# Two chained transformer blocks in one kernel, with and without the extra TensorE products in its waits

## What was changed

The helper that issues the extra products, its eight calls and the loop of eight small products in the beginning are taken out. One of the calls stands in the function of a conv layer, which runs twice: 40 products of 128x512 and 8 of 128x128 are gone. No wait, no operand and no other instruction is touched.

```diff
-            def turns(n_, bank):
-
-                for _ in range(n_):
-                    pe.matmul(ps[:, bank, :], ident, const[:, 0:FG], start=True, stop=True)
...
             pe.transpose(ps[:, 7, 0:KC], cond_rows, ident[0:KC, 0:KC]).then_inc(cond_tr, 1)
-            for _ in range(8):
-                pe.matmul(ps[:, 6, 0:P], ident, ident, start=True, stop=True)
             for l in range(2):
...
                     last.then_inc(router_rows, 1)
-                    turns(1, 6)
                     pe.wait_ge(router_sb, got(router_sb))
...
                     last.then_inc(router_logits, 1)
-                    turns(3, 6)
...
                     pe.matmul(ps[:, 5, 16:24], ones, chosen[:, 1, :], start=False, stop=True).then_inc(places, 1)
-                    turns(2, 6)
                     experts(main_pass, stream)
...
-            turns(12, 5)
             to_columns(H, bank=4)
             z = zrows(FA_DIM)
...
                 pe.wait_ge(conv_sb, got(conv_sb))
-                turns(4, 5)
                 to_columns(H, bank=4)
                 dense()

             conv_layer(0)
-            turns(5, 2)
             to_columns(H, bank=4)
             linear("kv")
...
                 last.then_inc(cmp_out, 1)
-            turns(9, 3)
             pe.wait_ge(kc_normed, got(kc_normed))
```

## The program it belongs to

```python
# first block, layers l = 0, 1
mod = silu(c) @ w_ada[l] + b_ada[l]                  # six vectors of 1024
h = rms_norm(x, g_norm_mix[l]) * (1 + sc1) + sh1
z = h @ w_in[l]                                      # 2884 columns: three mixers
x = x + g1 * (concat(dsa_mixer, hgrn2_mixer, gmlp_mixer) @ w_out[l])
h = rms_norm(x, g_norm_ffn[l]) * (1 + sc2) + sh2
y = swiglu(h) if l == 0 else moe_swiglu(h)           # F = 2816; 8 experts, top 2, F = 3584
x = x + g2 * y
x = rms_norm(x, g_final)
# second block
h = x + forgetting_attention(rms_norm(x, a_norm))    # 16 heads of 64
h = h + conv_ffn(rms_norm(h, f_norm[0]))             # F = 2816, a convolution of width 3
kc, vc, ks, vs, kw, vw = shared_kv(h)                # one projection to 768 columns, compression of keys
h = h + native_sparse_attention(rms_norm(h, b_norm), kc, vc, ks, vs, kw, vw)
out = h + conv_ffn(rms_norm(h, f_norm[1]))
```

## The kernel as it stood

| | before |
|---|---|
| median of three runs | 2475.71 us (2468.77 to 2479.25) |
| profiled execution, its own time | 2482.26 us |
| its span | 2480.2 us |
| TensorE busy | 2331.4 us (94%) |
| VectorE busy | 1838.7 us (74%) |
| ScalarE busy | 1330.6 us (54%) |
| mean HBM rate | 236 GB/s |
| share of TensorE in the chain that ended last | 85% |
| mean granted TensorE clock | 0.95 |

### Its profile

The page is one execution under the profiler, slowest core; times in us unless marked ns, Lnnn a source line. Parts: engine busy times, 40 slices in busy tenths (PEclk is TensorE's granted clock), DMA queues, the critical chain, the costliest instruction groups (busy, mean ns, idle before and its releaser), DMA issues.

```text
span 2480.2 us, 30703 instructions
## 1 busy us (share of the span) xinstructions
PE 2331.4 (94%) x12633; PEld 1916.2 (77%) x12633; DVE 1838.7 (74%) x2231; ACT 1330.6 (54%) x1335; POOL 34.2 (1%) x62
## 2 busy tenths in 40 slices
PE   7979999988899999999999999997989999888998
PEld 4666999657578888888888888875768997656998
DVE  4746564675778888888988888875747887765886
ACT  3332543442467777677777777763444433464432
POOL 1000000000000000000000000000000000000000
PEclk9988999997899999999999999997989999879999
DMA  9625655571589999999999999992415554402552
GB/s 345 234 111 186 196 187 187 198 268 43 156 298 352 365 350 365 352 360 355 362 354 361 353 362 355 361 347 100 157 32 180 186 184 131 135 1 84 185 185 101
DMA packets 281266, 584.43 MB, mean 236 GB/s; under 512 B 12014, under 2 KB 86876, under 8 KB 280992
## 3 DMA queue, kind: packets, MB, share of 16 engines
q1 hardware_dynamic: 277584, 572.33, 65.4%
q0 software_dynamic: 3536, 10.08, 1.4%
HBM read 581.32 MB, written 1.05 MB: 235 GB/s over the span
## 4 chain that ended last, share of the span: by engine, by line
PE 85%; DVE 8%; ACT 4%; DMA 2%; issue 1%; DVEq 0%; POOL 0%; ACTq 0%; POOLq 0%
PE ps L1256 24%; PE ps L1258 24%; PE ps L1257 24%; PE ps L1298 2%; DVE w_lo L1853 2%; PE ps L1362 1%; DMA raw<-in_w_ada 1%; PE ps L1377 1%; PE ps L1619 1%; PE ps L1400 1%; ACT arena L973 1%; PE ps L1477 1%; DVE arena L2061 1%; DVE arena L1870 1%; PE ps L1636 1%
## 5 line engine op out<-in xcount | busy, mean ns | idle before, releaser
L877 ACT ACTIVATE w_hi<-raw 128x2048 fp32r<-128x2048 f32 x500 | 948.7, 1906 | 435.0 <-PE ps L1258 317.0
L1853 DVE TENSOR_TENSOR w_lo<-raw,w_hi 128x2048 fp32r<-128x2048 f32 x500 | 1117.3, 2272 | 25.6 <-ACT w_hi L877 23.6
L1256 PE MATMUL ps<-w_hi,xT_hi 128*128 128x512 f32 (+1 forms) x1408 | 553.9, 393 | 14.0 <-DVE w_lo L1853 5.8
L1257 PE MATMUL ps<-w_lo,xT_hi 128*128 128x512 f32 (+1 forms) x1408 | 546.4, 388 | 0.0
L1258 PE MATMUL ps<-w_hi,xT_lo 128*128 128x512 f32 (+1 forms) x1408 | 546.3, 388 | 0.0
L1256 PEld LDWEIGHTS ps<-w_hi,xT_hi 128*128 128x128 f32 x1408 | 270.4, 192 | 69.3 <-issue 8.1
L1258 PEld LDWEIGHTS ps<-w_hi,xT_lo 128*128 128x128 f32 x1408 | 270.1, 192 | 54.0
L1257 PEld LDWEIGHTS ps<-w_lo,xT_hi 128*128 128x128 f32 x1408 | 270.8, 192 | 50.7
L1256 PE MATMUL ps<-xT_hi,w_hi 128*128 128x256 f32 x1056 | 299.7, 284 | 4.7 <-DVE xT_lo L1903 4.7
L1257 PE MATMUL ps<-xT_lo,w_hi 128*128 128x256 f32 x1056 | 299.4, 284 | 0.0
L1258 PE MATMUL ps<-xT_hi,w_lo 128*128 128x256 f32 x1056 | 299.4, 283 | 0.0
(11 more groups left out here) (345 smaller groups left out, 2050.2 us busy)
## 6 DMA issues: line engine op xcount, KB each, us to landing
raw<-in_moe_w_gate SPq DMA_DIRECT2D x112, 1024.0 KB, 5.9
raw<-in_moe_w_up SPq DMA_DIRECT2D x112, 1024.0 KB, 5.4
raw<-in_moe_w_down SPq DMA_DIRECT2D x112, 1024.0 KB, 5.7
raw<-in_w_ada SPq DMA_DIRECT2D x48, 1024.0 KB, 7.8
raw<-in_f_w_up SPq DMA_DIRECT2D x44, 1024.0 KB, 5.0
raw<-in_f_w_down SPq DMA_DIRECT2D x22, 1024.0 KB, 5.1
raw<-in_w_in SPq DMA_DIRECT2D x20, 1024.0 KB, 7.9
raw<-in_a_w_in SPq DMA_DIRECT2D x12, 1024.0 KB, 5.2
```

Source lines behind the costliest of these rows:

```text
L877: act.activation(w_hi[:, k % HI, 0:size], raw[:, r, 0:size], ACT.Copy).then_inc(ring.w_hi_ready, 1)
L1256: pe.matmul(out_, lh, rh, start=start, stop=False)
L1257: pe.matmul(out_, lh, rl, start=False, stop=False)
L1853: dve.tensor_tensor(w_lo[:, k % RAW, 0:size], raw[:, k % RAW, 0:size], w_hi[:, k % HI, 0:size].bitcast(F32), ALU.subtract).then_inc(ring.w ...
```

## A guess before measuring

TensorE was taken to bound the kernel where the change acts (busy 94% of the span). Place prices summed to 14.9 us less 1, some +14, taken as +11 for hidden work: 2487 us, between 2477 and 2499.

## Timing with the edit

The kernel needs nearly the same time, 0.32% more.

Without the fillers the kernel takes 2486.55 us (median of 12 runs, 2477.59 to 2490.19) against 2476.16 us (12 runs of the kernel before beside them). The ratio is 1.0032, with a 95% interval of 1.0020 to 1.0044: 7.9 us longer, between 5.0 and 10.9. The two medians lie 10.4 us apart; the text goes by the ratio and its interval. The profiled execution took 2487.9 us, its span 2485.8 us.

What follows compares the result with a forecast made beforehand.

Steps and rivals of the forecast that it cites:

- The mechanism: Behind waits: fillers keep TensorE's granted clock up; without them the products behind run at the low clock until it returns.
- the fillers' own busy time is no gain: Whole kernel: removed products sit in gaps where TensorE waits, so their busy time, about 42 us, is no gain.
- The step that assumed about 1 us freed: Where a filler overran the awaited operand: removal frees a few tenths of a us per place, about 1 us in all.
- The router's price: At the router: the gather of 3.7 us doubles at the low clock, about +4 us.
- The third stage was priced: Before the third stage: the first 24 narrow products also run low, with the transposes about +3.5 us.
- The conv layers were priced: Two conv layers: transposes and first products run at the low clock, +2.7 us each.
- The key-value projection, priced at +1.5: Key-value projection: five fillers did not hold the clock for the second transposes, so only about +1.5 us more.
- The sparse attention, priced at +0.5: Before the sparse attention: the clock was 0.50 anyway, so +0.5 us.
- The discount of 3 us for work hidden behind other engines: At the transposes: part of the some +14 us hides behind ScalarE and VectorE, so +11 us is taken.
- The way to the other side: Clock returns within transposes and gather; freed overruns and a first projection up to 2.7 us earlier give 2472 us; no separate chance.
- the forecast of 0 for the beginning: At the start: DMA is busy throughout, so removing the fillers there costs 0.

## Afterwards

### Why the prediction was right, and which prices were off

The forecast was 11 us more, 2487 us in a range of 2477 to 2499, with a change below 0.5% the likeliest; measured were 2486.55 us and 7.9 us more (ratio 1.0032, 1.0020 to 1.0044). The mechanism was right. That 2487 meets the median to half a microsecond is luck: several prices were off and made up for each other.

A place below is a wait in which fillers stood, with the products behind it. Its price by the traces is how much more a product behind it lags, against the same product of the kernel before, than one ahead of it; means are over ten kernels, one trace each.

- **The main cause is the granted clock of TensorE, first of all at the router.** Without its fillers the clock there is 0.50 for 17.1 us, in each of the five traces without them at full width; in the kernel before it was 1.00. The products that gather the first expert's rows take 415 ns instead of 275 ns each, and the first of the weight products behind it 0.79 us instead of 0.50. The place costs 6.0 us. With the router's six products alone taken out of the kernel before, it took 0.28% longer (0.14 to 0.41%). With all six kept but cut to 8 columns, the gather took 415 ns a product as well and the place cost 6.0 us: that they stand in the queue is not what helps. (The time, 1.0010 of before with 0.9994 to 1.0025, does not decide this.) At full width the six kept TensorE at work for 5.8 us, at 8 columns for 2.1 us.

- **That the fillers' own busy time is no gain was right.** The forecast put them in gaps. TensorE's busy time fell by 28.9 us, the idle stretches are ended by the same VectorE operations, and the span grew by 5.6 us.

- **The step that assumed about 1 us freed where fillers overran their wait brought nothing to be seen.** Behind the twelve fillers ahead of the third stage (the projection of the forgetting attention) the first transposes started 0.6 us after their rows were made. Without fillers they start at once, but at the low clock, and the last of them ends 3.7 us after the first rows were made instead of 2.6.

- **The router's price was near, but not for the reason given:** +4 us forecast, from a gather that doubles; 5.4 us by the traces. In the kernel after, the 6.0 us are 0.8 in the small products ahead of the gather, 3.1 in the gather and 2.1 in the first expert's weight products, which the forecast left out.

- **The third stage was priced at twice its mean cost:** +3.5 us forecast, 1.6 us by the traces. The forecast let the first narrow products run low on top of what was low before. But the clock was low in part of that stretch with fillers too. In two of the four traces without them it came back for a moment just there (in the kernel after 0.93 of full in 1708 to 1712 us, where it had been 0.51), and the place cost 1.1 and 1.5 us. In the other two it stayed low for 44.4 us, and the place cost 2.9 and 3.2 us, near the forecast. With the twelve products alone taken out the kernel took 0.9999 of the time before (0.9982 to 1.0016), which holds no loss as well as 3.5 us. In the kernel after, TensorE's wait between the transposes and the first product shrank from 0.92 to 0.36 us and took in part of the longer transposes.

- **The conv layers were priced at more than twice their cost:** +2.7 us each forecast, 1.1 and 1.3 by the traces, the largest error of the sum. Their 16 transposes take 3.65 us instead of 2.41 from the first start to the last end, but the wait for VectorE behind them shrinks from 0.92 to 0.29 us. The key-value projection, priced at +1.5, cost nothing by the traces: its second transposes ran low with the fillers too (1.95 us for eight). The sparse attention, priced at +0.5, lost 0.3 us and got them back within 15 us.

- **The discount of 3 us for work hidden behind other engines** made up for these prices: the sum without it was 14 us, above the interval of 5.0 to 10.9. Part of it is shown: the waits for VectorE that shrank at the third stage and the two conv layers make 1.8 us. The 11 us that it left still lie at the upper edge of the interval.

- **The way to the other side did not come:** a clock that returns at once, and an earlier start, for 2472 us. TensorE began its first projection 2.95 us earlier without the eight small products, but its 32 products took 8.62 us instead of 7.09. At 23 us it waited 1.31 us for weights from HBM, and the lead was gone, as the forecast of 0 for the beginning had it.

Ahead of the third stage the burst behind the wait ran at the lower clock: the 16 transposes took 3.61 us at 0.50 after 18.08 us of idling, and 1.91 us at 1.00 behind the twelve fillers (kernel before).

What stays open is the exact share of each place in the time. With the router's six products alone put back the kernel still took 1.0032 of the time before (1.0015 to 1.0049), though in its trace the gather was fast again and the router cost 1.6 us; with the conv layers' products put back as well, 1.0022 (1.0005 to 1.0039); with the router's and the third stage's put back, 1.0022 (1.0010 to 1.0034). All three lie some 3 to 4 us above the sum of the places that were left out, and not clear of it. All three also lack the fillers in the beginning, at the key-value projection and at the sparse attention. The traces give these three places next to nothing, the fit of all timed differences 2.7 us with a standard error of 1.5, and no run takes them out alone. The mean granted clock points the same way without settling it: 0.942 to 0.946 in the five kernels without them, 0.947 to 0.950 in the four that keep them and lack others.

### What to carry to other kernels

Products that nobody reads can pay off where TensorE waits for other engines: here their 41.8 us of busy time cost nothing (without them TensorE was busy 28.9 us less and the span was 5.6 us longer), and they bought about 5 us at one place by the traces (3.6 us by the fit of the times), where bursts of small products follow short waits (of 1.60, 2.44 and 1.39 us in the kernel after). Price them by the products behind the wait, at both values of the clock (0.50 and 1.00 here: 415 and 275 ns for a gather product), less the waits behind those that swallow the difference. The fillers at the key-value projection ended 2.35 us before their wait did and those at the sparse attention 2.97 us, and both bought next to nothing in the traces; that the early end is the reason is not shown. A place is best judged in several traces: the time of the whole kernel moves by more than any one place from one execution to the next (21 us over 31 executions), and a single trace can mislead by 2 us, as at the third stage.

### What had not been expected of the hardware

The clock's low stretches differ between executions also where nothing near was changed. The same stretch of the first block, in the kernel before and then in the kernel after:

```profile
588.00:592.00 4.00, 4.00 (x31) 3.73 (x29) 1.40 (x3) 0.81 (x1) 0.00 (x0) 0.50 0.01 4
592.00:596.00 4.00, 4.00 (x30) 3.70 (x29) 1.91 (x3) 0.81 (x1) 0.00 (x0) 0.59 0.00 0
```

```profile
588.00:592.00 4.00, 4.00 (x42) 3.73 (x40) 2.17 (x5) 0.81 (x1) 0.00 (x0) 0.89 0.01 4
592.00:596.00 4.00, 4.00 (x53) 3.75 (x52) 2.80 (x5) 1.57 (x2) 0.00 (x0) 1.00 0.00 0
```

No filler stands near it. The low clock ends some 7 us earlier in the second, which gains 3.1 us there. So it does, by the same 3.1 us, in the kernel with only the router's six products taken out, whose program is the same up to there. In the ten traces this stretch took between 3.2 us less and 2.7 us more than in the kernel before. Such places make up the spread: over 31 executions of the kernel before (2470.98 to 2492.16 us) the time grew by 0.34 us for each us at the clock of 0.50, with a correlation of 0.92. The time at 0.50 is an estimate from the mean granted clock and the span of each execution, with 1.00 taken for the rest, as in the ten traces.
